# Order of older outputs and value fills at the head seams of an attention block

## The edit

Before, TensorE's list at a seam is: queries, output 0, keys, output 1, scores 0, value fills 0 and 1, scores 1, value fills 2 to 4. After, it is: queries, keys, output 0, scores 0, output 1, scores 1, value fills 0 to 4. VectorE follows the same order. ScalarE copies the first three value fills between the exponentials of step 1, one ahead of each; the last two still follow the step.

```diff
--- before.py
+++ after.py
@@ -931,14 +931,20 @@
                     act.wait_ge(pT_in[part][par], before)
                 act.activation(split[part][par][:, 0, :], prob[:, cols[part][0]:cols[part][1]], ACT.Copy).then_inc(hi_ready[part], 1)
 
-            def step(h, i, par, first=False):
+            def step(h, i, par, first=False, fills=False):
                 st = h * NT + 2 * i + par
                 before = None if first else 16 * (h * HALF_NT + i)
+                if fills:
+                    values(h, 0, 1)
                 act.wait_ge(max_ready, st + 1)
                 act.wait_ge(lo_ready[0], st + 1)
                 exp(0)
+                if fills:
+                    values(h, 1, 2)
                 act.wait_ge(lo_ready[1], st + 1)
                 exp(1)
+                if fills:
+                    values(h, 2, 3)
                 act.wait_ge(s_free, (st + 1) * NE + 1)
                 high_half(0, par, before)
                 exp(2)
@@ -950,8 +956,7 @@
                 if first:
                     split_w_o(h)
                 step(h, 0, 0, first=first)
-                values(h, 0, 3)
-                step(h, 0, 1, first=first)
+                step(h, 0, 1, first=first, fills=True)
                 values(h, 3, NS)
                 if not last:
                     split_weights(h + 1)
@@ -1003,7 +1008,6 @@
                     fill(n + c, tb[c % 2], qT[0][:, s], qT[1][:, s], BANK, 1 / WS)
                 if not first:
                     inverse(h * NT - 1, 1)
-                    output(h * HALF_NT - 1, 0)
                 for c, (k0, w) in enumerate(SB):
                     s = slice(k0, k0 + w)
                     fill(n + QB + c, tb[(QB + c) % 2], kT[0][:, s], kT[1][:, s], w, 1 / WS)
@@ -1060,12 +1064,11 @@
                 queries_keys(h, first)
                 if first:
                     split_w_o(h)
-                else:
-                    output(h * HALF_NT - 1, 1)
-                step_of(h, 0, 0)
-                values(h, 0, 2)
-                step_of(h, 0, 1)
-                values(h, 2, NS)
+                for par in range(2):
+                    if not first:
+                        output(h * HALF_NT - 1, par)
+                    step_of(h, 0, par)
+                values(h, 0, NS)
                 step_of(h, 1, 0, None if last else split_weights)
                 step_of(h, 1, 1, None if last else split_w_o)
                 with dve.Fori(2, HALF_NT) as i:
@@ -1094,7 +1097,7 @@
                 if not isinstance(n, int) or n > 1:
                     pe.wait_ge(b_free, n - 1)
 
-            def queries_keys(h, first):
+            def queries_keys(h):
                 n = FILLS * h
                 pe.wait_ge(w_ready, 2 * h + 1)
                 for c in range(QB):
@@ -1103,8 +1106,6 @@
                         ins = three_pass(pe, tb[c % 2][:, :], [t[:, k, :] for t in w_h],
                                          [t[:, k, c * BANK:(c + 1) * BANK] for t in cqT], k == 0, k == RC - 1)
                     ins.then_inc(b_full, 1)
-                if not first:
-                    output(h, 0, 0)
                 for c, (k0, w) in enumerate(SB):
                     wait_bank(n + QB + c)
                     for k in range(KC):
@@ -1112,10 +1113,9 @@
                                          [t[:, k, k0:k0 + w] for t in ckvT], k == 0, k == KC - 1)
                     ins.then_inc(b_full, 1)
 
-            def values(h, c0, c1):
+            def values(h):
                 n = FILLS * h + QKF
-                for c in range(c0, c1):
-                    k0, w = SB[c]
+                for c, (k0, w) in enumerate(SB):
                     wait_bank(n + c)
                     for i in range(w // P):
                         keys = slice(k0 + i * P, k0 + (i + 1) * P)
@@ -1155,13 +1155,12 @@
                 ins.then_inc(o_full, 1)
 
             def head(h, first=False):
-                queries_keys(h, first)
-                if not first:
-                    output(h, 0, 1)
-                scores(h, 0, 0)
-                values(h, 0, 2)
-                scores(h, 0, 1)
-                values(h, 2, NS)
+                queries_keys(h)
+                for par in range(2):
+                    if not first:
+                        output(h, 0, par)
+                    scores(h, 0, par)
+                values(h)
                 with pe.Fori(1, HALF_NT) as i:
                     for par in range(2):
                         scores(h, i, par)
```

## What the kernel has to compute

```python
def attend(qn, qr, kn_, kr_, v_):
    s = (jnp.einsum('bqhd,bkhd->bhqk', qn, kn_) + jnp.einsum('bqhd,bkd->bhqk', qr, kr_)) * scale
    return jnp.einsum('bhqk,bkhd->bqhd', softmax_f32(s, v_.dtype), v_)

def block(i):                       # 16 blocks of 128 queries, 8 heads, 2304 keys
    sl = lambda a: lax.dynamic_slice_in_dim(a, i * QBLK, QBLK, 1)
    return attend(sl(qn_l), sl(qr_l), kn, kr, v)
# q = rmsnorm(h @ w_dq) @ w_uq ;  kn, v = rmsnorm(h @ w_dkv) @ w_ukv
```

## The kernel as it stood

| | before |
|---|---|
| median of 3 runs | 2787.75 us |
| the profiled execution, its own time | 2786.7 us |
| its span | 2785.1 us |
| TensorE busy | 2478.9 us, 89% |
| VectorE, ScalarE, GpSimd busy | 59%, 53%, 40% |
| TensorE busy from 815 to 870 us (a seam) | 52.84 of 55 us |
| two value fills on TensorE (start 850.72, next scores start 853.40) | 2.68 us |
| one older output on TensorE (start 868.74, first 17 products until 871.33) | some 2.9 us with its 18th |

### Profiler output for the unedited kernel

How to read it: one execution, slowest core, us unless ns; L and a number is a source line. 1 busy time by engine, 2 the same in 40 slices (tenths; PEclk the granted TensorE clock), 3 DMA queues, 4 the chain that set the end, 5 groups by cost and what they waited for, 6 DMA issues and landing times. The chain is left out here.

```text
span 2785.1 us, 56277 instructions
## 1 busy us (share of the span) xinstructions
PE 2478.9 (89%) x18693; PEld 1474.6 (53%) x18694; DVE 1634.5 (59%) x2879; ACT 1466.0 (53%) x2197; POOL 1108.1 (40%) x737
## 2 busy tenths in 40 slices
PE   6888889999999999999999969992899999999991
PEld 2455446666665666666666635552454555455440
DVE  3566645454545545454545534655787777876773
ACT  3566555565665656564655612332666555655653
POOL 0000026354554535454554500112455655655551
PEclk9999999999999999999999989995999999999996
DMA  7222138586785858586775863334999899998967
GB/s 262 91 91 91 45 74 163 105 158 127 139 160 111 154 96 164 101 159 121 138 147 107 161 204 125 121 122 157 347 326 343 258 286 310 327 312 242 312 188 267
DMA packets 767095, 502.17 MB, mean 180 GB/s; under 512 B 622482, under 2 KB 640570, under 8 KB 766992
## 3 DMA queue, kind: packets, MB, share of 16 engines
q1 hardware_dynamic: 742544, 458.17, 60.7%
q0 software_dynamic: 24496, 43.30, 7.3%
HBM read 303.82 MB, written 56.74 MB: 129 GB/s over the span
## 5 line engine op out<-in xcount | busy, mean ns | idle before, releaser
L874 POOL TENSOR_TENSOR attend_split<-attend_prob,attend_split 128x1024 f16<-128x1024 f32 (+1 forms) x256 | 601.4, 2369 | 602.8 <-ACT attend_split L932 602.8
L925 ACT ACTIVATE attend_prob<-attend_s_ps,attend_neg_max 128x1024 f32<-128x1024 f32 (+1 forms) x384 | 343.2, 897 | 412.3 <-DVE attend_neg_max L1025 412.3
L1019 DVE TENSOR_REDUCE attend_mx<-attend_s_ps 128x1 f32<-128x512 f32 (+1 forms) x640 | 393.3, 635 | 130.4 <-PE attend_s_ps L1140 116.2
L1152 PE MATMUL attend_o_ps<-attend_v,attend_pT 128*128 128x256 f16 x2304 | 399.3, 275 | 22.8 <-DMA attend_pT<-attend_split 19.1
L1154 PE MATMUL attend_o_ps<-attend_v,attend_pT 128*128 128x128 f16 x2304 | 391.9, 220 | 0.0
L932 ACT ACTIVATE attend_split<-attend_prob 128x1024 f16<-128x1024 f32 (+1 forms) x256 | 297.2, 1161 | 4.2
L2160 PE MATMUL experts_gu_ps<-gate_up_hi,experts_xThi 128*64 128x512 f16 x1280 | 257.2, 388 | 46.2 <-DVE gate_up_lo L1846 33.2
L1994 POOL DMA_INDIRECT x<-experts_y_out,experts_target x80 | 194.1, 2427 | 155.6 <-DVE experts_y_out L2098 118.4
L2160 PE MATMUL experts_gu_ps<-gate_up_lo,experts_xThi 128*64 128x512 f16 x1280 | 256.0, 386 | 0.0
L1152 PEld LDWEIGHTS attend_o_ps<-attend_v,attend_pT 128*128 128x128 f16 x2304 | 226.7, 98 | 55.3 <-DMA attend_pT<-attend_split 18.1
L2160 PE MATMUL experts_gu_ps<-gate_up_hi,experts_xTlo 128*64 128x512 f16 x1280 | 255.9, 385 | 0.0
(11 more groups left out here) (284 smaller groups left out, 4767.6 us busy)
## 6 DMA issues: line engine op xcount, KB each, us to landing
shared<-in_w_up SPq DMA_DIRECT2D x64, 1024.0 KB, 7.8
down_raw<-in_w_down SPq DMA_DIRECT2D x64, 1024.0 KB, 9.2
shared<-in_w_gate SPq DMA_DIRECT2D x32, 1024.0 KB, 6.2
gate_raw<-in_w_gate SPq DMA_DIRECT2D x32, 1024.0 KB, 6.1
shared<-in_mod_w SPq DMA_DIRECT2D x8, 2048.0 KB, 8.1
project_x_t<-in_xc SPq DMA_DIRECT2D x9, 1024.0 KB, 8.6
attn<-attend_o_out SPq DMA_DIRECT2D x128, 64.0 KB, 1.6
gate_up_hi<-attn SPq DMA_DIRECT2D x16, 512.0 KB, 3.9
```

Of the source, the lines that this page charges most:

```text
L874: pool.tensor_tensor(split[part][par][:, 1, :], prob[:, cols[part][0]:cols[part][1]], split[part][par][:, 0, :], ALU.subtract).then_inc(lo ...
L925: act.activation(prob[:, k0:k1], row[:, k0:k1], ACT.Exp, bias=neg_max[:, 1:2], scale=SOFTMAX_SCALE, accum_out=rsum[:, n:n + 1]).then_inc(s ...
L1019: step.did(dve.tensor_reduce(mx[:, c:c + 1], s_ps[:, c, 0:SB[c][1]], AX.X, ALU.max))
L1152: pe.matmul(o_ps[:, 0:2 * VD], pT[part][par][:, j, :], v[:, key, :, :].rearrange("p a n -> p (a n)"), start=(key == 0), stop=False)
```

## Expected

The prediction took TensorE to bound the kernel in attention. A net 2.7 us in each of seven heads, 19 us, with nothing from the first head, gave 2768 us, range 2757 to 2781.

## Timing with the edit

The kernel now needs 0.83% less time.

The kernel after takes 2763.91 us (median of 5 runs, 2758.36 to 2769.89), against 2787.7 us before: ratio 0.9917, 95% interval 0.9901 to 0.9933. By the medians that is about 24 us less. The profiled execution took 2769.89 us, the slowest of the five, against 2786.7 us for the profiled one before.

What follows compares the result with a forecast made beforehand.

Steps and rivals of the forecast that it cites:

- TensorE bounds the attention: In attention, TensorE almost never idle from 390 to 1615 us; idle falls at head seams, in four waits met 8 times each.
- The 1.60 us wait: Value stretch: third fill behind the second scores waited 1.60 us, as ScalarE did a step's exponentials before its copy; to about 0.4.
- The 1.51 us wait: Scores of the fourth step waited 1.51 us, as the last value copies held VectorE's negative maximum; to about 0.4 us.
- About 0.4 us of fill waits would remain per head: Value stretch at each seam: waits of about 0.4 us where there were 1.6, 0.3 and 1.5.
- About 0.4 us per head returns at the key fills: Start of the seam: about 0.4 us lost again where key fills now follow query fills directly.
- Net 2.7 us in each of seven heads: Head seams: 2.7 us saved in each of seven heads, 19 us in all; the first head gains nothing.
- The moved output hides the exponentials of the first scores: Between the first two scores: an older output, about 3 us of TensorE, covers the exponentials; the first head has none.
- The wait for transposes stays: Some 25 us after the value stretch: TensorE's wait for transposed probabilities, 19.1 us in 8 waits, should stay.

## Afterwards

### Why the prediction was right, and where it was not

The time of 2763.91 us lies 4 us below the 2768 us forecast and inside 2757 to 2781. The main cause: at each head's start VectorE, which works through its list in order, stood behind the low halves of value fills that ScalarE copied late, and so reduced the new scores' maxima late. TensorE then waited for a bank (1.6 us), for the last low halves (0.3 us) and for the next exponentials (1.5 us), 27.2 us in eight heads by the list of waits. The change leaves 2.2 us of it in that list. From the first query fill to the scores of the fourth step, a head's start (a seam) took 50.26 us before and takes 47.04 us after. Moving only ScalarE's copies in among the exponentials, with both other lists as before, took these waits to 0.3 us and the kernel to 2754.35 us. Keeping the change's lists but putting the copies behind the exponentials gave 2816.0 us.

- *TensorE bounds the attention, and its waits at the head seams are what can be won.* Right. Its busy time in the attention hardly moved (1182.4 to 1181.3 us) and its idle time fell from 49.6 to 27.7 us, which is nearly all of the gain. The page of the Trainium skill "Trainium Architecture — The Big Picture" says under "Inside one NeuronCore" that each engine has its own instruction stream, and that they meet only through semaphores. The trace agrees: VectorE idled 5.56 us at one low half, while the scores of the maxima behind it in its list were coming in.
- *The 1.60 us wait was that of the third fill behind the second scores, "because ScalarE did all of a step's exponentials ahead of its copy".* This step failed as put. The copy of the fill that held the bank was begun in time, at 859.80; VectorE wrote its low half only at 861.96, because it had begun the maxima late, at 858.54, having waited for the copies of the two fills before, made at 856.72 behind all exponentials of the head's first step. The late copies were others than the prediction named. That the wait would go was right.
- *The 1.51 us wait came from the last copies holding VectorE.* Right, though the negative maximum was begun at 871.84, not finished then. In the kernel after these copies still hold it (the negative maximum of the third step at 862.17), and TensorE's two further fills fill the time. Where these two fills stayed ahead of the second scores and only the outputs moved, the wait stayed in all eight heads (1.3 to 1.5 us). There ScalarE began the second step's exponentials 2.03 us after TensorE had done its scores (856.53 to 858.56), as in the kernel after (849.40 to 851.43), so what differs is TensorE's work behind them. It is not the only way: with the fills in their old place and all copies moved in among the exponentials, the wait was gone too.
- *About 0.4 us of fill waits would remain per head.* They are 0.7 us: three fills start some 0.24 us late (2.91, 1.59, 1.58 us apart for 2.68, 1.34, 1.34), below what the list of waits shows.
- *About 0.4 us per head returns at the key fills, which now follow the query fills directly.* This term was wrong: it was zero. TensorE starts a key fill some 0.28 us late twice per head before, and twice after as well, and the five key fills take 6.42 us in both (836.46 to 842.88, 827.31 to 833.73).
- *Net 2.7 us in each of seven heads.* This term was too small. Its own parts (1.6, 0.3 and 1.5, less 0.4 and 0.4) add up to 2.6, and the seam measures 3.2 us less (50.26 to 47.04). The two slips above, 0.7 and 0 for 0.4 and 0.4, nearly cancel. What is missing is in the waits themselves: taken from the list as 3.4 us, they are 3.95 us by the starts of TensorE's rows (held against unheld: fills 5.13 us for 3.35, the third step's scores 5.35 for 4.86, the output behind them 4.65 for 2.97). Seven heads at this rate give 22.5 us, not 19.
- *The moved output hides the exponentials of the first scores, except in the first head, which gains nothing.* Right; the first head even loses 0.9 us (27.44 to 28.36 us from its first scores to its fourth). With no output there, it waits 2.19 us, for 3.29 before (1.53, 0.41 and 1.35), and its clock, 1.00 before, then runs at 0.54 and 0.60 in two windows of 2 us, which costs about 1.7 us (2 x 0.46 + 2 x 0.40). With the fills moved and the outputs left as they were, every head had this wait, and the kernel took 2783.4 us.
- *The wait for transposes stays.* Right: 19.1 us before, 19.9 after.
- The forecast gave 19 us where 24 were measured by the medians. In the profiled executions, from the first scores to the last output's start, it is 24 us as well: 22.5 less in the seven seams, 0.9 more in the first head, 3.8 less between the seams and 1.4 more behind the last seam. The 3.8 us are no term of the forecast: between the seams the work is the same, but the clock fell behind five of the six waits for transposes there before and behind three of six after, at some 1.7 us each. Whether the change did that is not shown; it may be luck. Single runs of either kernel spread over 10 us.

### What to carry to other kernels

When a fast engine waits for a buffer, follow the chain back past the engine that frees it: the one named last may be late only because its list has something else in front that waits. Take the size of waits between short matmuls from the starts of the rows: here the list had 3.42 us where the starts gave 3.95, and missed three waits of 0.24 us altogether. Before reordering the bound engine, try moving the small copies of the engine upstream in among its long operations; here that one move was enough. Where a change moves two things, run each alone: the outputs' move gave 16 us, the fills' move nothing that could be told from noise, as TensorE had nothing left to do while the first exponentials were made.

### What the runs showed of the hardware that was not expected

A wait of TensorE can cost more than its length. With waits of 4.5 us in each head, TensorE's busy time in attention was 1197.4 us for 1182.4 us with the same matmuls: 15 us, on top of 12 us more idle time. Behind one of these waits the granted clock read 0.50 for a whole window of 3 us, which is 1.2 GHz. After waits of 2.2 us it is not certain: of two equal ones in one execution, 1.00 followed one and 0.69 (the mean of 3 us) the other. In the kernel before, two waits for transposes of 2.23 and 2.22 us were followed by 0.50 and by 1.00, each in a window of 2 us. The page of the Trainium skill "TensorE: Matmul & The Clock Gate", under "Part 1: The HAM clock gate (the "warmup" mystery)", says that this gate leaves the clock in one of two states, 1.2 or 2.4 GHz. By that, the 0.69 is a mixture of both within 3 us, and the 0.50 of the full window agrees.
